# Dense attention in 64-row matmul tiles that alternate banks, with the value matmuls two pairs behind

## What was changed

All matmuls of the score and value steps become 64-row ones, always two at a time: one on rows 0 to 63 and one on rows 64 to 127, which write to different banks. The next step on the same data swaps the banks, and waits on a semaphore for the step before it on these banks. A score tile now has three such steps (parts 0, 1, 2), a value tile two. Steps of different tiles are interleaved, and the last score step of a pair's second tile comes after the first step of the next pair. The values are two pairs behind the scores; after a change of query block they are held back (none in pair 2, one in pair 3, two in pair 4). The last two pairs of values of a half keep 128-row matmuls (PV5_whole). D5 and the work of the other engines are unchanged.

```diff
-        def S5(q, kt0):
-            hp, cs = q // 8, blk512(q % 8)
-            for kt in (kt0, kt0 + 1):
-                sl = SLOT_OF[q, kt]
+        LO, HI = slice(0, 64), slice(64, 128)
+        def S5(q, kt, part):
+            hp, cs, ks, n = q // 8, blk512(q % 8), slice(kt * 128, (kt + 1) * 128), 32 * q + kt
+            sl = SLOT_OF[q, kt]
+            b = 2 * (sl % 3)
+            if part == 0:
                 slot_free(sl)
-                for i in range(2):
-                    e.matmul(out=ps[2 * (sl % 3) + i], lhsT=kn[i][:, kt * 128:(kt + 1) * 128], rhs=qn[i][:, cs], start=True, stop=False)
-            for kt in (kt0, kt0 + 1):
-                sl = SLOT_OF[q, kt]
-                for i in range(2):
-                    rows = slice(i * 64, i * 64 + 64)
-                    ins = e.matmul(out=ps[2 * (sl % 3) + i], lhsT=kpeT[rows, kt * 128:(kt + 1) * 128], rhs=qpe[hp][rows, cs], start=False, stop=True)
-                ins.then_inc(sem("S5"), 1)
+                e.matmul(out=ps[b], lhsT=kn[0][LO, ks], rhs=qn[0][LO, cs], start=True, stop=False)
+                e.matmul(out=ps[b + 1], lhsT=kn[1][HI, ks], rhs=qn[1][HI, cs], start=True, stop=False).then_inc(sem("Sfirst"), 1)
+            elif part == 1:
+                e.wait_ge(sem("Sfirst"), n + 1)
+                e.matmul(out=ps[b + 1], lhsT=kn[1][LO, ks], rhs=qn[1][LO, cs], start=False, stop=False)
+                e.matmul(out=ps[b], lhsT=kn[0][HI, ks], rhs=qn[0][HI, cs], start=False, stop=False).then_inc(sem("Ssecond"), 1)
+            else:
+                e.wait_ge(sem("Ssecond"), n + 1)
+                e.matmul(out=ps[b], lhsT=kpeT[LO, ks], rhs=qpe[hp][LO, cs], start=False, stop=True)
+                e.matmul(out=ps[b + 1], lhsT=kpeT[HI, ks], rhs=qpe[hp][HI, cs], start=False, stop=True).then_inc(sem("S5"), 1)
...
-        def PV5(q, kt0):
-            G = q * 16 + kt0 // 2
-            if kt0 == 0 and q >= 1:
-                e.wait_ge(sem("nc5"), q)
+        def PV5(q, g, t, part):
+            G, kt = q * 16 + g, 2 * g + t
+            if part == 0:
+                if t == 0 and g == 0 and q >= 1:
+                    e.wait_ge(sem("nc5"), q)
+                if t == 0 and G >= 1:
+                    e.wait_ge(sem("PV5"), G if g != 2 or q % 8 == 0 else G - 1)
+                e.wait_ge(sem("P5"), SLOT_OF[q, kt] + 1)
+            elif t == 0:
+                e.wait_ge(sem("PVfirst"), G + 1 - 2 * (q // 8) + (1 if g == 1 and q % 8 > 0 else 0))
+            for rows, i in ((LO, part), (HI, 1 - part)):
+                ins = e.matmul(out=ps[6 + i], lhsT=vtok[rows, kt, i * 128:(i + 1) * 128], rhs=PT5[G % 3][rows, t, i * 512:(i + 1) * 512],
+                               start=(kt == 0 and part == 0), stop=(kt == 31 and part == 1))
+            if t == 1:
+                ins.then_inc(sem("PV5" if part == 1 else "PVfirst"), 1)
...
+        def pair5(q, m, values_of):
+            a, b = 2 * m, 2 * m + 1
+            S5(q, a, 0)
+            if m > 0:
+                S5(q, a - 1, 2)
+            elif q % 8 > 0:
+                S5(q - 1, 31, 2)
+            if not values_of:
+                S5(q, b, 0)
+                S5(q, a, 1)
+                S5(q, b, 1)
+                S5(q, a, 2)
+                return
+            PV5(*values_of[0], 0, 0)
+            S5(q, a, 1)
+            PV5(*values_of[0], 1, 0)
+            for at in values_of[1:]:
+                PV5(*at, 0, 0)
+                PV5(*at, 1, 0)
+            S5(q, b, 0)
+            S5(q, a, 2)
+            PV5(*values_of[0], 0, 1)
+            S5(q, b, 1)
+            PV5(*values_of[0], 1, 1)
+            for at in values_of[1:]:
+                PV5(*at, 0, 1)
+                PV5(*at, 1, 1)
...
-            for n in range(128):
-                q, kt0 = hp * 8 + n // 16, 2 * (n % 16)
-                if kt0 == 6 and n >= 16:
-                    D5(q - 1)
-                S5(q, kt0)
-                if n > 0:
-                    PV5(hp * 8 + (n - 1) // 16, 2 * ((n - 1) % 16))
-            PV5(hp * 8 + 7, 30)
+            for q in range(hp * 8, hp * 8 + 8):
+                for m in range(16):
+                    if q % 8 == 0:
+                        pair5(q, m, ((q, m - 2),) if m >= 2 else ())
+                    elif m < 2:
+                        pair5(q, m, ((q - 1, 14 + m),))
+                    elif m < 5:
+                        if m == 3:
+                            D5(q - 1)
+                        pair5(q, m, ((), ((q, 0),), ((q, 1), (q, 2)))[m - 2])
+                    else:
+                        pair5(q, m, ((q, m - 2),))
+            S5(hp * 8 + 7, 31, 2)
+            for g in (14, 15):
+                PV5_whole(hp * 8 + 7, g)
```

More of the change, by code:

```diff
@@ L733, in PV5, with PV5_whole @@
+        def PV5_whole(q, g):
+            G = q * 16 + g
             for t in range(2):
-                kt = kt0 + t
-                e.wait_ge(sem("P5"), SLOT_OF[q, kt] + 1)
+                e.wait_ge(sem("P5"), SLOT_OF[q, 2 * g + t] + 1)
                 for i in range(2):
-                    ins = e.matmul(out=ps[6 + i], lhsT=vtok[:, kt, i * 128:(i + 1) * 128], rhs=PT5[G % 3][:, t, i * 512:(i + 1) * 512],
-                                   start=(kt == 0), stop=(kt == 31))
+                    ins = e.matmul(out=ps[6 + i], lhsT=vtok[:, 2 * g + t, i * 128:(i + 1) * 128], rhs=PT5[G % 3][:, t, i * 512:(i + 1) * 512],
+                                   start=False, stop=(g == 15 and t == 1))
```

## The computation

```python
  q_b = jnp.concatenate([q_nope, q_pe], axis=-1)          # 128 + 64
  k_b = jnp.concatenate([k_nope, k_pe], axis=-1)
  o_b = dense_attention(q_b, k_b, v_b, (B_NOPE + B_ROPE) ** -0.5).reshape(B, S, B_WIDTH)

def dense_attention(q, k, v, scale):                      # per block of queries
  s = jnp.einsum('bqhd,bkhd->bhqk', qb, k).astype(jnp.float32) * scale
  p = jax.nn.softmax(s, axis=-1).astype(v.dtype)
  return jnp.einsum('bhqk,bkhd->bqhd', p, v)
```

## The kernel as it stood

| | us |
|---|---|
| time, median of 3 | 2652.76 |
| lowest of 3 | 2649.34 |
| span of the profiled execution, slowest core (its own time) | 2655.1 |
| spans of the 8 cores | 2643.7 to 2655.1 |
| TensorE matmul busy | 2510.4 (95%) |
| VectorE busy | 1584.2 (60%) |
| ScalarE busy | 1366.9 (51%) |
| L1464, VectorE's running sum, 240 times | 555.1 |
| L1122, the exponentials, 512 times | 496.4 |
| L711 and L737, 128-row score and value matmuls, 1024 each | 267.0 and 266.3 |
| L716, 64-row score matmuls, 1024 | 154.9 |

### Its profile

The page is one execution under the profiler, slowest core; times in us unless marked ns, Lnnn a source line. Parts: engine busy times, 40 slices in busy tenths (PEclk is TensorE's granted clock), DMA queues, the critical chain, the costliest instruction groups (busy, mean ns, idle before and its releaser), DMA issues.

```text
span 2655.1 us, 42133 instructions; the slowest of 8 cores (2643.7 to 2655.1 us)
## 1 busy us (share of the span) xinstructions
PE 2510.4 (95%) x14600; PEld 1098.2 (41%) x14600; DVE 1584.2 (60%) x1798; ACT 1366.9 (51%) x1811; POOL 261.2 (10%) x390
## 2 busy tenths in 40 slices
PE   5999999999999999999986999999999999999998
PEld 2444444444333334333323444444444444444443
DVE  6666555555998996999973444444444444444433
ACT  3454457776887875888854332333323233332321
POOL 1000011110000000010110211102021110201120
PEclk9999999999999999999987999999999999999999
DMA  9745264447993002020014324233242423423241
GB/s 200 197 137 151 88 159 93 96 93 181 117 110 44 9 5 44 13 80 18 20 36 163 119 72 151 96 111 119 79 142 70 150 93 111 124 83 112 73 141 64
DMA packets 148027, 263.37 MB, mean 99 GB/s; under 512 B 60128, under 2 KB 101088, under 8 KB 145248
## 3 DMA queue, kind: packets, MB, share of 16 engines
q0 software_dynamic: 37552, 120.09, 19.7%
q1 hardware_dynamic: 110272, 140.59, 18.4%
HBM read 240.18 MB, written 65.54 MB: 115 GB/s over the span
## 4 chain that ended last, share of the span: by engine, by line
PE 80%; DVE 6%; issue 5%; ACT 5%; DMA 3%; SPq 1%; another core or an unknown queue 0%; ACTq 0%; DVEq 0%; POOL 0%; POOLq 0%
PE psum L947 11%; PE psum L924 10%; PE psum L932 9%; PE psum L737 7%; PE psum L602 7%; PE psum L711 6%; PE psum L832 4%; PE psum L716 4%; PE psum L627 3%; PE psum L653 2%; PE psum L855 2%; PE psum L900 2%; DVE arena L1464 2%; PE psum L632 2%; PE psum L598 2%
## 5 line engine op out<-in xcount | busy, mean ns | idle before, releaser
L1464 DVE TENSOR_TENSOR arena<-arena 128x2048 f32<-128x2048 f32 x240 | 555.1, 2313 | 43.6 <-ACT arena L1122 21.5
L1122 ACT ACTIVATE arena<-psum 128x1024 bf16<-128x1024 f32 x512 | 496.4, 1022 | 120.6 <-PE psum L716 107.6
L1220 ACT ACTIVATE arena<-psum 128x512 f32<-128x512 f32 x176 | 105.0, 596 | 473.2 <-PE psum L924 473.0
L924 PE MATMUL psum<-arena 128*128 128x512 bf16 x1408 | 334.8, 381 | 7.3 <-DMA arena<-wu_bf 6.0
L932 PE MATMUL psum<-arena 128*128 128x512 bf16 x1408 | 333.3, 380 | 0.0
L947 PE MATMUL psum<-arena 128*128 128x512 bf16 x1408 | 315.6, 379 | 0.0
L1561 DVE SCALAR_TENSOR_TENSOR arena<-arena,psum 128x512 f32<-128x512 f32 x176 | 120.9, 687 | 323.5 <-ACT arena L1220 321.6
L711 PE MATMUL psum<-arena 128*128 128x512 bf16 x1024 | 267.0, 380 | 16.0 <-ACT arena L1122 13.5
L737 PE MATMUL psum<-arena 128*128 128x512 bf16 x1024 | 266.3, 382 | 11.3 <-ACT arena L1077 10.1
L602 PE MATMUL psum<-arena 128*128 128x512 bf16 x960 | 219.7, 387 | 9.0 <-DVE arena L1331 4.1
L1042 ACT ACTIVATE arena<-psum 128x896 bf16<-128x896 f32 (+2 forms) x192 | 177.7, 930 | 70.6 <-PE psum L632 70.5
(11 more groups left out here) (147 smaller groups left out, 2860.9 us busy)
## 6 DMA issues: line engine op xcount, KB each, us to landing
arena<-wg_bf POOLq DMA_DIRECT2D x176, 256.0 KB, 3.0
arena<-wu_bf POOLq DMA_DIRECT2D x176, 256.0 KB, 3.1
arena<-x SPq DMA_DIRECT2D x64, 512.0 KB, 6.7
out<-arena SPq DMA_DIRECT2D x32, 512.0 KB, 3.0
lat_d<-arena SPq DMA_DIRECT2D x8, 1024.0 KB, 6.7
wg_bf<-w_gate POOLq DMA_DIRECT2D x1, 5632.0 KB, 51.8
wu_bf<-w_up POOLq DMA_DIRECT2D x1, 5632.0 KB, 106.4
wd_bf<-w_down POOLq DMA_DIRECT2D x1, 5632.0 KB, 158.3
```

What stands on the lines that cost most here:

```text
L924: ins = e.matmul(out=ps[j % 2], lhsT=wgu[J % 3][:, 0, c, :], rhs=hgF[:, c, :], start=(c == 0), stop=(c == 7))
L1122: e.activation(out=PT5[G % 3][:, kt % 2, :], in_=psum[:, SLOT_OF[q, kt] % 3 * 1024:SLOT_OF[q, kt] % 3 * 1024 + 1024], func=AF.Exp, scale=S ...
L1464: e.tensor_tensor(out=accD, in0=accD, in1=PT5[G % 3].rearrange("p a b -> p (a b)"), op=ALU.add).then_inc(sem("ad"), 1)
```

## Forecast, written ahead of the run

TensorE (2.37 us a pair) and VectorE (2.395 us) were taken to set attention's pace together. Seven blocks at 1.2 us and seven at 0.8 us give 14 us, less 2 us for the ends, 12 us: 2640 us, range 2620 to 2664.

## On the chip

The edit cost 0.95% of the run time.

The kernel after the change took 2678.5 us (median of 4 executions, 2674.6 to 2679.1) against 2652.7 us before: a ratio of 1.0095, with a 95% interval of 1.0082 to 1.0107. It is slower by some 25 us, outside the range of the prediction and on the other side of the kernel before.

What follows compares the result with a forecast made beforehand.

Steps and rivals of the forecast that it cites:

- The pace of TensorE: Attention steady state: a pair of key tiles keeps ten passes, 2.13 us, and loses 0.24 us of mode changes from 2.37 us.
- the way to a slower kernel that the prediction had named: Completion waits or weight loads add 0.04 us per pass: 2.53 us a pair, 41 us more, 2694 us; no separate chance given.
- VectorE as the floor: Attention stage: VectorE's own work of 39.5 to 40.2 us a query block stays; only its idle time can end.
- the 61 us of TensorE time: Attention stage: TensorE time saved by removing both mode changes, 256 x 0.24 us.
- The idle time at the start of a block: VectorE's pause after a query-block change is mostly covered by filled probability buffers: 1.2 us from seven blocks, 0.8 from seven more.
- the sum took 12 us off: Whole kernel: expected net gain, 14 us from the query blocks less 2 us for the ends.
- the delay of the numerators: Start of a query block: numerators come a pair later, so ScalarE waits about 0.9 us there.
- the 14 us of the sum: Attention query blocks: gain of 1.2 us from each of seven blocks and 0.8 us from seven more.
- the ends of the halves: Each head pair ends with two value pairs instead of one; 2 us taken off the gain for the ends.

## Looking back

### Why the prediction was wrong

**The main cause of the slow-down is the new order of TensorE's steps at the start of a query block, which leaves ScalarE, and behind it VectorE, without work; stops of TensorE beside the weight traffic are the second.** VectorE's running sum waited 50.6 us for probabilities where it had waited 21.5 us, 29.1 us more, for a time that rose by about 25 us. In the changed kernel one step was moved: the last score step of key tile 5, which stood behind the sum over the partitions (D5), went ahead of it. The slowest core (median over the groups of four cores that share a die, here and below) went from 2674.2 us to 2653.3 us, 20.9 us less, beside 2649.0 us before the change. With the transfers of the feed-forward weights moved to the second half of the attention in both kernels, the same step was worth 17.5 us (2671.2 to 2653.7 us), and VectorE's wait fell from 54.7 to 25.6 us. The second comparison also holds in whole executions: their ratio to the kernel before went from 1.0107 (1.0067 to 1.0147) to 1.0032 (0.9989 to 1.0075), though the two intervals just meet. The first does not (1.0115, 1.0042 to 1.0187), so the 20.9 us rest on four dies.

The clearest place is the second half of the attention, where no stop longer than 0.2 us stood. There seven query blocks took 288.3 us before, 298.1 us after, and 286.6 us with the one step moved (means of eight cores, of four in the last). It needs no new tiles for an order to cost this much: the delayed order of the values with the old 128-row matmuls and the old score steps put the slowest core at 2678.6 us. But that loss has another make-up, as told below.

**The pace of TensorE: right.** The prediction gave a pair ten passes of 0.213 us without the changes of mode, 2.13 us for 2.37 us. Measured: 2.16 us. (The sum was a little high: 0.86 / 4 is 0.215 and not 0.213, so that a pair gives back 0.21 us, 54 us for 256 pairs and not 61.) A pair has 20 matmuls where it had 12; the additional ones, their weight loads and the waits between the steps cost next to nothing in steady state, so the way to a slower kernel that the prediction had named, 0.04 us on each pass, was not the one. The Trainium skill says in "TensorEngine Tiling (Array Packing)", Key Properties, that a change of tiling mode drains TensorE and that tiles work side by side; the traces agree, with 0.11 us at each change before and 2.16 us for a pair without any.

**VectorE as the floor: right.** It said that VectorE's own work of 39.5 to 40.2 us a block would stay, so that the 61 us of TensorE time could not come back. VectorE's busy time was 1584.2 us before and 1585.0 us after, and no query block after the first of a half was shorter than 40.1 us.

**The idle time at the start of a block: this is the step that failed.** It read "TensorE, then faster than VectorE, fills the three probability buffers, so the pause at the block's start is mostly covered". The buffers did fill (ScalarE waited for VectorE before the end of a block), but the pause grew, from 0.93 us to 3.72 us in a block of the second half. Where the sum took 12 us off, some 25 us came on top. The prediction counted how far ahead the probabilities were, and did not walk through TensorE's queue in order. Three things stood there:

- The last score step of a pair's second tile comes after the first step of the next pair. Where D5 is put between two pairs, that step waits behind D5 and behind D5's own wait. In one block ScalarE had finished tile 4 at 1132.13 us of the span and got tile 5 at 1135.93 us. Before, the scores of tile 5 were complete when D5 began.
- D5 needs VectorE's finished sum. A TensorE that runs ahead of VectorE arrives too early: D5 waited for it 12 times (8.5 us in all), where it had waited once (3.4 us). TensorE idled, and D5 took 3.23 us instead of 1.95 us where the granted clock had dropped to 0.57. The wait by itself seems not to be the large part: with D5 four key tiles later it was gone, and the slowest core came to 2666.4 us, 7.8 us less and not 20.9, though there ScalarE waited 9.9 us longer for value matmuls. The moved step took most of D5's wait away too, so the 17.5 and 20.9 us hold both.
- The values of the block before are finished a pair later, and those of the new block are held back and caught up in one pair. With 128-row matmuls ScalarE waited 23.4 us for these sums instead of 1.8 us, and 23.7 us for held-back values to free a probability buffer. The prediction had the delay of the numerators in words (0.9 us a block) and the second wait not at all. In the changed kernel they come to 9.2 us (0.66 us a block) and 9.0 us, and they are as large with the step moved, so they are not what that step gave back. No run leaves the values in their old order with the new tiles, so their price in time stays open.

The size of the gain was also too high, order apart. In the halves without traffic seven blocks with the step moved took 286.8 us (first half) and 286.6 us (second half), where the kernel before had 292.0 and 288.3 us, in its first half with the traffic. That is 5.2 and 1.7 us, 7 us for the 14 us of the sum. What the ends of the halves cost (2 us in the sum) no run separates.

**What the sum did not have: TensorE standing still with nothing to wait for.** In the changed kernel stops of 1 to 3.4 us without a releaser add up to 3.4 to 12.0 us a core in the first half of the attention; before there were at most 1.3 us. They came with 20 matmuls a pair instead of 12 and beside heavy DMA traffic. With the transfers of the feed-forward weights moved to the second half, the stops moved there on all eight cores (4.0 to 16.4 us) and none over 0.2 us was left in the first half, whose seven blocks then took 292.1 us instead of 299.6 us, as in the kernel before (292.0 us). With 128-row matmuls no single stop was over 0.2 us. In 355 us around the first half the busier of the two DMA queues that bring instructions moved 25 packets after and 14 before, one packet in 355 / 25 = 14.2 us; and the stops above 1 us on the slowest core lie one, two or three times 13.6 to 15.1 us apart, with the transfers in the first half and with them in the second. That the stops are waits for instructions is the reading that fits all of this; no record names the wait itself. In "Runtime: NRT & Kernel Launch", Instruction fetch mechanics, the Trainium skill describes that an engine streams its instructions over a DMA queue of its own in blocks of 16 KiB; by the page of the profile 2.42 MB came in 148 packets, which agrees with that size. It also takes these loads to be hidden, and here, beside the weight traffic, they seem not to have been; the measurement decides. With both the step and the transfers moved, three query blocks with such stops were 10.6 us longer on one core than the blocks after them.

The two causes are not additive terms that were split cleanly. The order's part is shown by what its removal brought (17.5 and 20.9 us of the slowest core). That of the stops is shown half by half: moving the traffic took 7.5 us off the first half, put them back in the second (298.1 to 303.5 us), and so left the whole almost as it was (2674.2 to 2671.2 us).

### What to carry to other kernels

A faster engine doesn't only wait less, it also arrives earlier: look in its queue for each instruction that needs the engine it has overtaken, and at what stands behind that instruction. Put whatever feeds a third engine ahead of it; here one step in another place was worth 17 to 21 us. When a change gives an engine many more instructions, look at what else the DMA engines carry at that time.

### What the runs showed of the hardware

- Two 64-row matmuls side by side on different banks, with a semaphore wait at the steps and a change of weights each time, kept the pace of 128-row ones: 2.16 us for ten passes of 512 columns, against 2.37 us with two changes of mode.
- Idle time of TensorE was followed by a stretch at a lower clock, which cost time on top. After 4 us in which it was busy for 1.46 us, it was granted 0.57 of its clock in the next 4 us, and four fp32 matmuls took 3.23 us there instead of 1.95 us; after the stop of 3.40 us, 0.66 and 0.50 in the next two stretches of 2 us.
- Stops of TensorE of up to 4.0 us without a releaser appeared where 64-row tiles and a DMA share of about 0.5 came together, and in neither alone: none over 0.2 us with the same tiles at a share of 0.03 or 0.13, nor with 128-row tiles at a share of 0.47. They did not have to come: two cores of one run, granted 0.90 and 0.89 there, had none with both. On the slowest cores of two runs they came some 14.5 us or two or three times that apart, and the busier instruction queue moved a packet each 14.2 us.
